# Reordering the second output product and writing out the last two expert groups of a two-block network

**Trace summary.** One profiled execution on the slowest core, in us unless ns is written; L12 is line 12 of the kernel. 1 busy time (PEld: TensorE's weight loads), 2 busy tenths in 40 slices (PEclk: granted clock), 3 DMA queues, 4 the chain that ended last, 5 costly groups with the idle time before them and its releaser, 6 DMA issues.

```text
span 3492.9 us, 41870 instructions
## 1 busy us (share of the span) xinstructions
PE 3424.5 (98%) x15760; PEld 2822.4 (81%) x15760; DVE 2244.0 (64%) x2053; ACT 1395.4 (40%) x1077; POOL 478.5 (14%) x293
## 2 busy tenths in 40 slices
PE   8999999999999999999998999999999999999997
PEld 7888888878887888788777888888888888888886
DVE  7664546788877887764575493445666655555555
ACT  6343433343333333433544334444333333333332
POOL 0000005200000000100000287663000000000000
PEclk9999999999999999999999999999999999999999
DMA  7555557788888887644444456777666565555552
GB/s 266 194 185 185 189 191 253 295 315 314 323 298 305 313 315 288 233 181 143 160 182 170 172 216 219 235 234 270 222 223 230 197 223 203 203 196 201 204 199 89
DMA packets 148932, 789.14 MB, mean 226 GB/s; under 512 B 14316, under 2 KB 47356, under 8 KB 61656
## 3 DMA queue, kind: packets, MB, share of 16 engines
q1 hardware_dynamic: 85680, 610.47, 48.2%
q0 software_dynamic: 25840, 145.80, 11.4%
q10 hardware_dynamic: 37312, 31.46, 2.8%
HBM read 751.96 MB, written 35.71 MB: 226 GB/s over the span
## 4 chain that ended last, share of the span: by engine, by line
PE 89%; DVE 5%; ACT 3%; issue 3%; DMA 1%; DVEq 0%; ACTq 0%; SPq 0%; POOLq 0%
PE ps L1744 27%; PE ps L1746 27%; PE ps L1745 27%; PE ps L1772 2%; ACT hi L530 2%; PE ps L2235 2%; DVE adaacc L1259 1%; DMA adaraw<-in_w_ada 1%; DVE lo L993 1%; PE ps L1938 1%; DVE y L1674 0%; PE ps L1874 0%; PE ps L1851 0%; PE ps L2060 0%; DVE hTl L1001 0%
## 5 line engine op out<-in xcount | busy, mean ns | idle before, releaser
L530 ACT CAST hi<-raw 128x2048 fp32r<-128x2048 f32 x576 | 1100.0, 1910 | 1861.5 <-PE ps L1746 1847.7
L993 DVE TENSOR_TENSOR lo<-raw,hi 128x2048 fp32r<-128x2048 f32 x500 | 1145.1, 2291 | 876.0 <-ACT hi L530 862.8
L1744 PE MATMUL ps<-hi,hTh 128*128 128x512 f32 x3008 | 1189.7, 396 | 4.5 <-DVE hTl L1001 4.5
L1746 PE MATMUL ps<-hi,hTl 128*128 128x512 f32 x3008 | 1173.5, 390 | 0.0
L1745 PE MATMUL ps<-lo,hTh 128*128 128x512 f32 x3008 | 1172.6, 390 | 0.0
L1744 PEld LDWEIGHTS ps<-hi,hTh 128*128 128x128 f32 x3008 | 566.2, 188 | 127.3 <-issue 8.6
L1746 PEld LDWEIGHTS ps<-hi,hTl 128*128 128x128 f32 x3008 | 565.5, 188 | 119.1
L1745 PEld LDWEIGHTS ps<-lo,hTh 128*128 128x128 f32 x3008 | 566.2, 188 | 113.2
L1744 PE MATMUL ps<-hi,pactTh 128*128 128x512 f32 x1024 | 403.0, 394 | 7.5 <-DVE pactTl L1667 4.6
L1746 PE MATMUL ps<-hi,pactTl 128*128 128x512 f32 x1024 | 399.8, 390 | 0.0
L1745 PE MATMUL ps<-lo,pactTh 128*128 128x512 f32 x1024 | 399.5, 390 | 0.0
(11 more groups left out here) (347 smaller groups left out, 2279.7 us busy)
## 6 DMA issues: line engine op xcount, KB each, us to landing
raw<-in_w_peer SPq DMA_DIRECT2D x256, 1024.0 KB, 4.8
raw<-in_w_ffn SPq DMA_DIRECT2D x132, 1024.0 KB, 6.3
adaraw<-in_w_ada POOLq DMA_DIRECT2D x96, 1024.0 KB, 6.8
raw<-in_w_first SPq DMA_DIRECT2D x88, 1024.0 KB, 4.8
raw<-in_w_second SPq DMA_DIRECT2D x72, 1024.0 KB, 4.8
raw<-in_w_merge SPq DMA_DIRECT2D x28, 1024.0 KB, 5.6
w_scratch<-wst ACTq DMA_DIRECT2D x32, 512.0 KB, 3.3
wc<-w_scratch POOLq DMA_DIRECT2D x32, 512.0 KB, 4.7
```

Source lines behind the costliest of these rows:

```text
L530: nc.scalar.copy(hi[:, s, :], raw[:, s, :]).then_inc(hi_done, 1)
L993: V.tensor_tensor(lo[:, s, :], raw[:, s, :], hi[:, s, :].bitcast(F32), ALU.subtract).then_inc(lo_done, 1)
L1744: T.matmul(out, th[stat], hi[:, s, cut], start=start, stop=False)
L1746: return T.matmul(out, tl[stat], hi[:, s, cut], start=False, stop=stop)
```

**Timings so far.**

- median of 3 runs: 3498.85 us (3495.52 to 3499.11)
- profiled execution: 3494.47 us, span 3492.9 us
- TensorE (PE) busy: 3424.5 us, 98% of the span
- VectorE (DVE) / ScalarE (ACT) / GpSimd (POOL) busy: 2244.0 / 1395.4 / 478.5 us
- mean granted TensorE clock: 0.994
- DRAM traffic: 226 GB/s over the span
- chain that ended last: PE 89%, DVE 5%, ACT 3%, issue 3%, DMA 1%

**Computes.**

```python
def _hybrid_mixer(h, ...):
    proj = h @ w_in                       # queries, keys, values, forget gates, lx, ly
    attn = _forgetting_attention(q, k, v, log_f)          # width 1024
    xc = _causal_depthwise_conv(lx, conv_w, conv_b)
    lru = _rg_lru(xc, ...) * jax.nn.gelu(ly)              # width 1024
    merged = jnp.concatenate([_rmsnorm(attn, g_attn_out), _rmsnorm(lru, g_lru_out)], axis=-1)
    return merged @ w_out

def _peer(h, w_q, k1, k2, u, vt):
    ...                                   # 16 experts of 16384 for each of 8 heads, weights w
    act = jax.nn.gelu(jnp.einsum('thkd,td->thk', ug, hx)) * wx
    return jnp.einsum('thk,thkd->td', act, vg)

def second_block(x, c, ...):
    ...
    x = x + ga1[:, None, :] * mix
    h = _rmsnorm(x, g_ffn[l]) * (1.0 + sc2[:, None, :]) + sh2[:, None, :]
    x = x + ga2[:, None, :] * _peer(h, ...)
    return _rmsnorm(x, g_final)
```

**Modification.** In the output product, the pieces run in a new order: the attention pieces of chunks 0, 1 and 2, then their recurrence pieces, then all four pieces of chunk 3. Before, chunks 0 and 1 went first in this way, then chunks 2 and 3 in full. Three open sums need a third pair of banks of PSUM (`OUT_BANK`), the chunks are added to `x` at other pieces (`OUT_DONE`), and the sum of squares of chunk 2 moves from piece 13 to 11. Ahead of that product, in chunk 9 of the input product, the turn of chunk 8 (a gate chunk) moves from after piece 0 to after piece 1, and the first attention fold moves from piece 1 to piece 0 on ScalarE and VectorE. In the experts, the last turn of the loop is written out (`mixed_group` with an integer), and in it the turn of the last group, with its split, stands after piece 5, into `hTh`/`hTl` in place of `pactTh`/`pactTl`; before, it stood after the loop.

```diff
-OUT_PIECES = [(0, 0), (0, 1), (1, 0), (1, 1), (0, 2), (0, 3), (1, 2), (1, 3)] + [(c, g) for c in (2, 3) for g in range(4)]
-OUT_DONE = {5: 0, 7: 1, 11: 2, 15: 3}
+OUT_PIECES = [(c, g) for gs in ((0, 1), (2, 3)) for c in range(3) for g in gs] + [(3, g) for g in range(4)]
+OUT_BANK = (0, 2, 6, 0)
+OUT_DONE = {7: 0, 9: 1, 11: 2, 15: 3}
...
 # ScalarE
                     if (c, s) == (9, 0):
                         act.wait_ge(sem("tanh"), 8)
                         nc.scalar.activation(uT[:], uT[:], ACT.Sqrt).then_inc(sem("root2"), 1)
-                    if (c, s) == (9, 1):
                         fold_hi(FOLD_ATT, attTh, 0)
...
-                if n in (7, 9, 13):
-                    c = (7, 9, 13).index(n)
+                if n in (7, 9, 11):
+                    c = (7, 9, 11).index(n)
                     act.wait_ge(sem("out2_sum"), c + 1)
                     squares(4, c, x)
...
-            with act.Fori(EARLY - 1, PEER_GROUPS - 1) as b:
+            def mixed_group(b):
                 for j in range(8):
                     round_piece(2 * b + (Q_PEER + 1 + j // 4 + 1), j % 4)
...
+                    if isinstance(b, int) and j == 5:
+                        act.wait_ge(sem("peer_tr"), b + 2)
+                        nc.scalar.copy(hTh[:, 0:4], quarters(4)).then_inc(sem("peer_hi"), 1)
+
+            with act.Fori(EARLY - 1, PEER_GROUPS - 2) as b:
+                mixed_group(b)
+            mixed_group(PEER_GROUPS - 2)
-            peer_hi(PEER_GROUPS - 1, 0)
...
 # VectorE
                     if (c, s) == (9, 0):
+                        fold_attention(0)
                         dve.wait_ge(sem("dec"), 8)
                         dve.wait_ge(sem("i_used"), 8)
                         step(V.scalar_tensor_tensor(bx[:], dec[:], 1.0, bx[:], ALU.add, ALU.mult))
                     if (c, s) == (9, 1):
-                        fold_attention(0)
                         dve.wait_ge(sem("root2"), 1)
                         step(V.tensor_tensor(bx[:], bx[:], uT[:], ALU.mult))
...
-                    V.tensor_tensor(mt2[:], pair(2 * (c % 2)), gain, ALU.mult).then_inc(sem("out2"), 1)
+                    V.tensor_tensor(mt2[:], pair(OUT_BANK[c]), gain, ALU.mult).then_inc(sem("out2"), 1)
...
-            with dve.Fori(EARLY - 1, PEER_GROUPS - 1) as b:
+            def mixed_group(b):
...
+                    if isinstance(b, int) and j == 5:
+                        dve.wait_ge(sem("peer_hi"), b + 2)
+                        V.tensor_tensor(hTl[:, 0:4], quarters(4), hTh[:, 0:4].bitcast(F32), ALU.subtract)\
+                            .then_inc(sem("peer_lo"), 1)
+
+            with dve.Fori(EARLY - 1, PEER_GROUPS - 2) as b:
+                mixed_group(b)
+            mixed_group(PEER_GROUPS - 2)
-            peer_lo(PEER_GROUPS - 1, 0)
...
 # TensorE
                     wide_piece(Q_IN2 + c, s, 2 * (c % 2))
-                    if s == 0 and c - 1 in TURNED:
+                    if s == (1 if c == 9 else 0) and c - 1 in TURNED:
                         in_turn(c - 1)
...
             for n, (c, g) in enumerate(OUT_PIECES):
                 q, s = divmod(4 * Q_OUT2 + n, 4)
-                if g == 0:
-                    pe.wait_ge(sem("in_out"), 9 + c) if c < 2 else pe.wait_ge(sem("out2"), c - 1)
+                if g == 0 and c < 2:
+                    pe.wait_ge(sem("in_out"), 9 + c)
+                if g == 0 and c == 2:
+                    pe.wait_ge(sem("fold_t"), FOLD_LRU)
+                if g == 0 and c == 3:
+                    pe.wait_ge(sem("out2"), 1)
                 if c == 0:
                     pe.wait_ge(sem("fold_lo"), FOLD_ATT + g + 1)
...
-                        ins = split_products(ps[:, 2 * (c % 2) + m, :], th, tl,
+                        ins = split_products(ps[:, OUT_BANK[c] + m, :], th, tl,
...
-            with pe.Fori(EARLY - 1, PEER_GROUPS - 1) as b:
+            def mixed_group(b):
...
                     if j == 1:
                         peer_turn(b)
-            peer_turn(PEER_GROUPS - 1)
+                    if isinstance(b, int) and j == 5:
+                        peer_turn(b + 1)
+
+            with pe.Fori(EARLY - 1, PEER_GROUPS - 2) as b:
+                mixed_group(b)
+            mixed_group(PEER_GROUPS - 2)
             for s in range(4):
-                peer_down(PEER_GROUPS - 1, QUADS - 1, s, 0)
+                if s == 0:
+                    pe.wait_ge(sem("peer_lo"), PEER_GROUPS)
+                pe.wait_ge(sem("y_sum"), 4 * PEER_GROUPS + (s - 3))
+                down_piece(QUADS - 1, s, 6 if s % 2 == 0 else 2, hTh[:, 0:4], hTl[:, 0:4])
```

**Effect.** About level: a run takes 0.44% less time than it did.

| | before | after |
|---|---|---|
| median of 6 runs each | 3498.98 us (3495.52 to 3502.97) | 3483.34 us (3481.59 to 3487.38) |
| profiled execution, span | 3494.47 us, 3492.9 us | 3487.38 us, 3485.8 us |
| TensorE busy | 3424.5 us | 3426.2 us |

The kernel is faster: the ratio after to before is 0.9956 (95% interval 0.9946 to 0.9967), 15.6 us less by the medians.

The account below looks back on a forecast made before the run. TensorE, busy 98% of the span, was taken to set the time, so only its standstills and slow restarts could be won: 5.4 + 1.8 + 7.4 = 14.6 us, from 3498.85 to 3484 us, between 3477 and 3492.

Parts of the forecast that it names:

- one term of the sum: Turn of chunk 8: TensorE's 1.8 us wait for ScalarE's copy into stage was to go.
- The output product: Second output product: two attention pieces ahead of the hTl wait remove 3.8 us standstill and 1.6 us slow matmuls, 5.4 us.
- The turns: Turn of chunk 8: one piece later the copy into stage is long done, so 1.8 us of wait go.
- The claim behind the step: At chunk 8's turn: VectorE, nearly packed, does the attention fold earlier, the recurrence later, and the same work in sum.
- The last group: Last expert group: moving its turn after piece 5 of the group before removes 4.6 us idle and 2.8 us slow matmuls, 7.4 us.
- Its two terms: Last expert group: 4.6 us idle before its products, and 2.8 us from slow matmuls after.
- the half clock's 2.8 us: Last expert group: 17 matmuls take 6.6 us at 0.57 of the clock where 3.8 would do.
- The way to the other side: Attention fold delays recurrence beyond two pieces' cover and early turn waits several us, restarting at half clock: about 3507 us; slower 0.03.

**Why the prediction was right.**

**The main cause.** TensorE stood still in a few places where it waited for a small chain of other engines, and two of these waits, of 3.8 and 4.6 us, also cost it the full clock for some us after (granted clock 0.79 and 0.57 in the windows there, 1.00 after the change). The change put independent pieces into these waits. The medians fell from 3498.98 to 3483.34 us, 15.6 us; three stretches of the trace became 3.2, 5.7 and 7.3 us shorter, 16.3 us together, and each of the three parts of the change, alone, shortened its own stretch by the same amount. The forecast was 3484 us. That it lies within 1 us of the median is in part luck: the gain's interval is 11.5 to 18.9 us, one term of the sum was too small by 1.4 us, and in the trace 1.9 us were lost again between the changed places.

**The output product: forecast 5.4 us, measured 5.7.** Two attention pieces were to cover a wait of 3.8 us for the recurrence half's rest, and the half clock behind it was to go as well. With the new order alone that stretch went from 77.97 to 72.23 us; by the starts of the matmuls before, 4.0 us of this were the standstill and 1.8 us the slow matmuls behind it. The reason given, that the fold is released by earlier pieces and does not move against them, was read from the dependences and is borne out: the chain from the releasing piece to the fold's rest took 10.85 us before and 10.86 us after. No wait came back: neither for the rests that VectorE makes later, nor for the reused bank.

**The turns: forecast 1.8 us, measured 3.2. This step was mis-sized.** Only the wait of the gate chunk's turn was counted. The wait of 0.66 us of an attention turn for the attention fold (the block of turned tiles) went too, with that fold made one piece earlier, and the wait of chunk 9's turn shrank from 0.69 to 0.38 us: 2.8 us in waits, and the rest in the short gaps around them. The earlier fold and the later turn were not tried one without the other. The claim behind the step held. VectorE was close to fully used there (15.5 of the 16 us from 1772 us before), which might have made the recurrence late; with the turns moved alone, the wait for the recurrence half was still 3.8 us, so what was won ahead of it was kept.

**The last group: forecast 7.4 us, measured 7.3.** The early turn was expected to wait next to nothing for its product; it was held up by 0.2 us. With this part alone, the last stretch went from 64.02 to 56.70 us. Its two terms were separated: 18 unused matmuls in the old wait kept the clock at 1.00, and the stretch became 2.72 us shorter though the products started as late as before; the other 4.6 us are the wait. That the half clock's 2.8 us came out so closely is luck: forecast and measurement rest on the same trace before the change, and two other traces with the same last group were 0.1 and 1.1 us shorter there (63.93 and 62.90 us). Writing the loop's last pass out, with the turn left late, gave a ratio of 1.0006 (0.9997 to 1.0016): it is needed only so that the turn can be put elsewhere in the last pass.

**The way to the other side did not occur.** The fear was that the earlier attention fold delays the recurrence, and that the early turn waits several us. Neither wait appeared in the trace. The 3507 us named for that case was not worked out from a row, and no run shows such a case.

**What stays open.** The three parts alone won 8.0, 4.7 and 8.6 us by their medians, 21.3 us, more than the 15.6 us of the whole. Each carries an interval of about 3 us to either side and the whole one of 3.7; taken as independent these allow, by estimate, about 6.6 us between the two sums, and 5.7 us lie between them. In the profiled executions, one of each kernel, the stretch between the output product and the last group took 1549.9 us with the whole change and 1548.0 to 1548.1 us with each part alone, which would be 1.9 us of the difference. Spread of runs is therefore a likely cause, but it is not shown.

The Trainium skill, "TensorE: Matmul & The Clock Gate", section "What's actually happening", says that "the default state is throttled, and activity releases the throttle". The trace before the change agrees: after the wait of 4.6 us the matmuls of 512 columns started 0.43 us apart at the lower level, 1.2 GHz, then 0.23 us apart at 2.4 GHz.

**What to carry to other kernels.**

In a kernel whose TensorE is busy 98% of the span, list its waits one by one, and price each as the wait and the slow matmuls behind it: here a wait of 3.8 us cost 5.7 us in all, and one of 4.6 us between 6.0 and 7.3 us. Then look for a piece that needs nothing of the chain waited for and put it ahead, after seeing what releases that chain: if TensorE's own earlier pieces do, the fold stays where it is and the wait can be covered, and what is won further ahead is not lost at it. A loop's last pass may have to be written out to make room for such a move; that alone wins nothing.

**What was not expected of the hardware.**

The half clock after the same wait is not of one size. After 4.6 us of standstill at the same place, the kernel before ran 13 matmuls slow, about 0.43 us apart, and the kernel with its last groups written out and the turn left late ran 7; the stretches differ by 1.3 us. The writing out is not the reason: with only the output product reordered, and the last group as before, 7 ran slow as well, and the stretch was 1.1 us shorter. The Trainium skill, "TensorE: Matmul & The Clock Gate", section "What's actually happening", calls the number of slow matmuls at a kernel's start run-variable; these traces show the like after a wait inside the kernel. In the same way the products after the norm behind the output product, whose waits were the same 8.9 us before and after, began with 10 slow matmuls after the change and 3 before, and their first piece took 7.3 us where it had taken 6.0. The wait of 3.8 us, by contrast, cost the same in all five traces that have it: the stretch around it took 77.95 to 77.99 us.

Half-clock stretches also fall in stages that no edit touched, and one of them made a good part of the difference between the two profiled executions ahead of the changed part. By the same roundings of ScalarE, the execution after the change was 1.3 us late at one (it began at 780.94 us before, at 782.22 after) and 5.4 us late at the next (790.24 and 795.61). Between the two, VectorE waited 1.3 us longer for a load into `adaraw`, TensorE waited 3.1 us, where it had waited 1.7, for the `factTl` that VectorE made behind it, and the clock fell. Before (a line of the timeline and one of the windows):

```profile
776.61 0.76 DVE L1257 TENSOR_SCALAR adaacc<-adaraw,cs 128x1024 f32<-128x1024 f32 x1 [0.36 <-DMA adaraw<-in_w_ada]
...
784.00:792.00 8.00, 8.00 (x35) 6.30 (x34) 5.71 (x4) 1.76 (x1) 1.05 (x2) 1.00 0.87 322
```

and after:

```profile
779.34 0.76 DVE L1263 TENSOR_SCALAR adaacc<-adaraw,cs 128x1024 f32<-128x1024 f32 x1 [1.65 <-DMA adaraw<-in_w_ada]
...
784.00:792.00 8.00, 6.71 (x14) 2.96 (x15) 7.61 (x7) 0.12 (x1) 0.53 (x1) 0.57 0.92 337
```

Of the 4.1 us lost here, 1.4 us are the longer wait, and the rest goes with the granted clock of 0.57. Another 1.2 us were lost between the roundings at 1480.45 and 1497.71 us (1486.34 and 1504.77 after); from 1480 to 1490 and from 1490 to 1500 us the clock read 0.69 and 1.00 before, 0.69 and 0.62 after. The other 1.8 us of the 7.1 came in small steps. A gain of 0.4% is read from stretches and medians, not from two spans.
